# A causal convolution of 31 taps in a hybrid mixer: half of its channels moved from VectorE to TensorE

## The chip, the cores and the metric

The kernel runs on one core of one Trainium2 chip. The metric is the device time of one execution in microseconds (us), the median of the runs listed below. The engines of a core work side by side and meet only at semaphores: TensorE (PE in the profile, PEld its weight loads), VectorE (DVE), ScalarE (ACT), GpSimd (POOL) and SyncE (SP).

## What is computed

The program is one block with attention, a state space model and retrieved experts, and then two layers of a second block: a feed-forward network, four mixers side by side, an output projection, another feed-forward network. The change lies in one of the four mixers, a causal depthwise convolution over 512 tokens, which runs once in each of the two layers:

```
C_CHANNELS = 256
C_KERNEL = 31

def conv_mixer(u, w_dw, b_dw, g_norm):
    a, gate = jnp.split(u, 2, axis=-1)
    h = a * jax.nn.sigmoid(gate)
    h = lax.conv_general_dilated(h, w_dw.astype(h.dtype), window_strides=(1,),
                                 padding=[(C_KERNEL - 1, 0)],
                                 dimension_numbers=('NWC', 'WIO', 'NWC'),
                                 feature_group_count=C_CHANNELS) + b_dw
    return jax.nn.silu(rmsnorm(h, g_norm))
```

Each channel is gated, and its token t becomes the sum over j of tap j times the gated value 30 - j tokens back, plus a bias. Then the 256 channels of a token are normalized together.

## The kernel before

Channels lie on the 128 partitions and tokens along the rows, so that the 256 channels are two halves, m = 0 and 1, of 128 partitions by 512 tokens. `CU` holds four arrays of 128x512: the values of both halves (0 and 1) and their gates (2 and 3), which four projections `cu` bring. `H[:, m]` is the gated half m with 32 columns of zeros in front, `AC[:, m]` the result. `ve_conv` does all taps on VectorE: one tensor_scalar for tap 0 with the bias (L3534), then 30 scalar_tensor_tensor of 128x512 (L3537), each `AC = H shifted by j * tap j + AC`; after every fourth tap the generator yields.

A projection multiplies the normalized input (`XH` and `XL`, its upper and lower part) with a weight that is also split in two (`wlast`, `wtwo`): ScalarE writes the upper part (L355), VectorE the lower (L365), and TensorE makes three products in fp32r for each one that is wanted (`three`, L374 to L376). ScalarE or VectorE takes the result from PSUM (L3378, L3386, L3417 or L3444).

The stage is written as generators, one for each strand and engine: `p` the 18 projections, `c` the convolution, `x` the scores of the index, `y` the search for the largest scores (VectorE only, L3634 and L3636), `h` the heads' norms, `g` the decays. A function, `order1`, merges them into a fixed order of turns that is the same for every engine:

```
| p0 | p1 c0 c1 | p2 c2 c3 | p3 c4 c5 | p4 c6 c7 | p5 x0 x1 | p6 c8 x2 x3
| p7 c9 x4 y0 x5 h0 | p8 c10 x6 y1 x7 h1 | p9 c11 x8 y2 x9 | p10 c12 x10 y3 x11
| p11 c13 y4 y5 | p12 c14 y6 y7 | p13 c15 y8 y9 | p14 c16 y10 y11 g0
| p15 c17 y12 y13 g1 | y14 ... y17 p16 c18 y18 g2 | y19 ... y22 p17 c19 y23
```

The projections are p0 `cu` 0, p1 `cu` 2, p2 and p3 `iq`, p4 `ik`, p5 and p6 `cu` 1 and 3, p7 `aqk`, p8 `av`, p9 and p10 `cq`, p11 `ckv`, p12 `kpe`, p13 `bg`, p14 `bv`, p15 `br`, p16 `bq`, p17 `bk`. VectorE does the taps of half 0 in c0 to c7, those of half 1 in c8 to c15, three or four in a step. An x step is two products of TensorE for the index (L3575), two activations that take them (L3589) and two sums on VectorE (L3618, L3620); two PSUM banks are used in turn for them, so that the third product of a turn waits for the first activation. In c8 ScalarE does the sigmoid of the second gate (L3506) ahead of the activations of x2. In c16 ScalarE squares `AC` (L3511), in c17 TensorE sums the squares (L3492), in c18 and c19 VectorE makes a diagonal of the roots (L3553), and later TensorE spreads them with one fp32 product (L3499). g0 is one small product (L3683), taken by VectorE (L3692). Every engine works through its own instructions in order. PSUM has 8 banks; the projections take five of them in turn (0 to 4), the index 5 and 6, the small sums 7.

Of the kernel before, what the change touches and what calls it, by code (L numbers as in the profile page):

```python
# [13 lines left out]
ALU = mybir.AluOpType  # L14
# [29 lines left out]
def bc(ap, pos, n):  # L44
# [8 lines left out]
                         "xvar", "xsd", "hvar", "hsd", "hsq", "dsd", "drstd", "dsq", "dss", "csq", "css", "csd", "dhv", "dhs",  # L53
                         "bsq", "bhv", "bhs"),
          "quarters": ("m1", "n5", "n7", "m2", "n6", "m3", "n4", "sxh", "syh", "szh", "swh", "sxl", "syl", "szl", "swl", "s4", "t", "u2", "silu1", "silu2",
                       "traw", "thi", "tlo"),
          "operands": ("qn", "kn", "kT", "xM", "xTM", "xMT", "xHM", "xLM", "kv0", "SI", "dt", "mag", "gsub", "gexp", "gg",
                       "xn", "index", "gelu", "act", "topped")}
SHARED = {event: name for name, events in SHARED.items() for event in events}
# [3110 lines left out]
class Mixer:  # L3170
# [132 lines left out]

    def pe_proj1(self):
        k, l, XH, XL = self.k, self.l, self.XH, self.XL
        pe_opening(k, ("cu", l, 0), self.norm, XH, XL, 0, 5)
        yield
        pe_proj(k, ("cu", l, 2), XH, XL, 0, 5)
        yield
        for m in range(2):  # L3310
            pe_proj(k, ("iq", l, m), XH, XL, 0, 5)
            yield
        pe_proj(k, ("ik", l), XH, XL, 0, 5)
        self.pe_tokens("iw", 64, 8)
        yield
        for m in (1, 3):
            pe_proj(k, ("cu", l, m), XH, XL, 0, 5)
            yield
        pe_tok(k, ("aqk", l), 512, XH, XL, AT4, 0, 5)
        yield  # L3320
        pe_tok(k, ("av", l), 256, XH, XL, AT4, 0, 5)
        yield
        for m in range(2):
            pe_proj(k, ("cq", l, m), XH, XL, 0, 5)
            yield
        pe_proj(k, ("ckv", l), XH, XL, 0, 5)
        yield
        pe_proj(k, ("kpe", l), XH, XL, 0, 5)
        self.pe_latents()
        self.pe_tokens("kp", 32, 32)  # L3330
        yield
        pe_proj(k, ("bg", l), XH, XL, 0, 5)
        yield
        for key in ("bv", "br"):
            pe_tok(k, (key, l), 256, XH, XL, AT4, 0, 5)
            yield
        pe_proj(k, ("bq", l), XH, XL, 0, 5)
        yield
        pe_proj(k, ("bk", l), XH, XL, 0, 5)

    def pe_latents(self):

# [138 lines left out]

    def pe_conv(self):
        k, pe, at, l = self.k, self.k.pe, self.k.at, self.l
        for _ in range(17):
            yield
        pe.wait_ge(*at("csq", l))
        o = k.open(7, 8, "css", l)
        for i in range(4):  # L3490
            for j in range(2):
                last = pe.e.matmul(o[:, i:i + 1], self.csq[:, j, 128 * i:128 * i + 128], k.ones[:, 0:1],  # L3492
                                   start=j == 0, stop=j == 1)
        last.then_inc(*pe.up("css", l))
        for _ in range(3):
            yield
        o = k.open(7, 8, "crow", l)
        pe.wait_ge(*at("cdiag", l))
        pe.e.matmul(o, k.ones[:, :], self.crs, start=True, stop=True).then_inc(*pe.up("crow", l))  # L3499

    def ac_conv(self):
        k, ac, at, l = self.k, self.k.ac, self.k.at, self.l
        a = ac.e.activation
        for m in range(2):
            ac.wait_ge(*at("pj", ("cu", l, 2 + m)))
            a(self.CU[:, 2 + m, :], self.CU[:, 2 + m, :], ACT.Sigmoid).then_inc(*ac.up("cgate", l, m))  # L3506
            for _ in range(8):
                yield
        ac.wait_ge(*at("conv", l, 1))
        ac.wait_ge(*at("dss", l))  # L3510
        a(self.csq, self.AC, ACT.Square).then_inc(*ac.up("csq", l))  # L3511
        yield
        yield
        ac.wait_ge(*at("cvar", l))
        a(self.CR, self.CR, ACT.Sqrt).then_inc(*ac.up("csd", l))
        for _ in range(3):
            yield
        for j in range(2):
            ac.wait_ge(*at("cn", l, j))
            a(self.YC[:, j, :], self.YC[:, j, :], ACT.Silu).then_inc(*ac.up("yc", l, j))  # L3520

    def ve_conv(self):
        k, ve, v, at, l = self.k, self.k.ve, self.k.ve.e, self.k.at, self.l
        v.memset(self.H[:, :, 0:32], 0.0)
        for m in range(2):
            ve.wait_ge(*at("pj", ("cu", l, m)))
            ve.wait_ge(*at("cgate", l, m))
            ve.after().tensor_tensor(self.H[:, m, 32:544], self.CU[:, m, :], self.CU[:, 2 + m, :],
                                     ALU.mult).then_inc(*ve.up())
            for j in range(31):  # L3530
                wc = k.col(f"cw{l}", 31 * m + j)
                src = self.H[:, m, 2 + j:2 + j + 512]
                if j == 0:
                    ve.after().tensor_scalar(self.AC[:, m, :], src, wc, k.col(f"cb{l}", m), ALU.mult,  # L3534
                                             ALU.add).then_inc(*ve.up())
                else:
                    ve.after().scalar_tensor_tensor(self.AC[:, m, :], src, wc, self.AC[:, m, :], ALU.mult,  # L3537
                                                    ALU.add).then_inc(*ve.up())
                if j == 30:
                    ve.note("conv", l, m)  # L3540
                if j % 4 == 3 or j == 30:
                    yield
# [923 lines left out]
```

## Time and profile before

| | us |
|---|---|
| runs | 3800.92, 3802.94, 3808.05 |
| median | 3802.94 |
| the profiled execution | 3804.55 |
| its span, first to last instruction | 3803.3 |
| outside the span | 1.25 |
| TensorE busy in the span | 3610.9 |
| VectorE busy | 2725.6 |
| ScalarE busy | 1543.3 |

The page of the profile gives busy time by engine; the timeline lists instructions in order of time, with the idle time ahead of them and what ended it; the chain follows the execution back from its last instruction, at each step to what released it; the table of stretches gives the busy time of each engine between two times, and the granted clock of TensorE as a share of full speed. In the first of the two layers the stage lies at about 1964 to 2145 us, in the second at about 3072 to 3254 us; the rows below are mostly of the second.

### The profile page before, as it was taken

To read this page: it belongs to the slowest core of one execution; us is meant where nothing else is said; L and a number is where in the kernel's file an instruction comes from. 1 tells how busy PE (TensorE), PEld (TensorE's weight loads), DVE (VectorE), ACT (ScalarE), POOL (GpSimd) and SP (SyncE) were. 2 spreads that over 40 slices of the span, in tenths; PEclk is the share of its full clock that TensorE was granted. 3 is DMA by queue.
4 is the path that set the end of the run, shared out by engine and by line. 5 is a ranking of instruction groups with operands and counts; after the bars stand their busy time and mean duration, and the time that the engine had idled before them with its cause. 6 is when DMAs were issued, how large, how long until landed. Compare 5 with 4: busy or idle time off the path is not lost.

```text
span 3803.3 us, 54158 instructions
## 1 busy us (share of the span) xinstructions
PE 3610.9 (95%) x21058; PEld 3173.5 (83%) x21058; DVE 2725.6 (72%) x4630; ACT 1543.3 (41%) x2744; POOL 982.3 (26%) x970
## 2 busy tenths in 40 slices
PE   9879999999999999999999689999999999689999
PEld 7767899988888888899877568998899877468997
DVE  5645899988788888688367935873687378746863
ACT  3254333444333333444333334443444343344442
POOL 8510012211445545045000100550154000101530
PEclk9679999999999999999999899999999998799999
DMA  3003288899999999456322103653365221013652
GB/s 131 12 1 94 89 257 269 268 320 331 365 379 382 396 393 388 152 162 172 120 62 72 36 1 94 177 162 120 91 187 163 89 73 55 20 39 109 188 153 72
DMA packets 296767, 631.83 MB, mean 166 GB/s; under 512 B 22256, under 2 KB 161680, under 8 KB 296384
## 3 DMA queue, kind: packets, MB, share of 16 engines
q1 hardware_dynamic: 249184, 456.30, 35.1%
q0 software_dynamic: 47232, 171.99, 15.5%
q8 instruction: 167, 2.74, 0.3%
q14 instruction: 88, 0.72, 0.1%
q10 hardware_dynamic: 96, 0.08, 0.0%
HBM read 574.54 MB, written 53.74 MB: 165 GB/s over the span
## 4 chain that ended last, share of the span: by engine, by line
PE 78%; DVE 8%; DMA 2%; ACT 2%; issue 1%; POOL 0%; DVEq 0%; SPq 0%; ACTq 0%; POOLq 0%
PE ps L374 24%; PE ps L375 23%; PE ps L376 23%; DVE arena L3537 1%; PE ps L2070 1%; PE ps L3075 1%; DVE arena L3636 1%; PE ps L607 1%; DVE st L3634 1%; PE ps L3103 1%; PE ps L3078 1%; DVE wlast L365 1%; DMA wraw<-in_ut 1%; PE ps L3085 0%; PE ps L3575 0%
## 5 line engine op out<-in xcount | busy, mean ns | idle before, releaser
L374 PE MATMUL ps<-XH,wlast 128*128 128x256 f32 (+3 forms) x2032 | 673.3, 331 | 17.7 <-DVE XL L654 12.6
L375 PE MATMUL ps<-XL,wlast 128*128 128x256 f32 (+3 forms) x2032 | 658.6, 324 | 0.0
L376 PE MATMUL ps<-XH,wlast 128*128 128x256 f32 (+3 forms) x2032 | 658.2, 324 | 0.0
L365 DVE TENSOR_TENSOR wlast<-wraw,wlast 128x1024 fp32r<-128x1024 f32 x310 | 378.9, 1228 | 228.1 <-ACT wlast L355 227.2
L355 ACT ACTIVATE wlast<-wraw 128x1024 fp32r<-128x1024 f32 x310 | 325.9, 1057 | 289.9 <-PE ps L376 223.6
L374 PEld LDWEIGHTS ps<-XH,wlast 128*128 128x128 f32 x2032 | 390.6, 192 | 41.3 <-issue 20.7
L376 PEld LDWEIGHTS ps<-XH,wlast 128*128 128x128 f32 x2032 | 390.0, 192 | 16.0
L375 PEld LDWEIGHTS ps<-XL,wlast 128*128 128x128 f32 x2032 | 390.8, 192 | 14.8
L365 DVE TENSOR_TENSOR wtwo<-wraw,wtwo 128x1024 fp32r<-128x1024 f32 x164 | 200.7, 1226 | 188.6 <-ACT wtwo L355 188.5
L2155 POOL DMA_INDIRECT arena<-in_u,arena x128 | 149.1, 1165 | 586.4 <-DVE arena L2256 431.8
L2155 POOL DMA_INDIRECT arena<-in_v,arena x128 | 226.3, 1768 | 205.2 <-DVE X L2279 101.4
L355 ACT ACTIVATE wtwo<-wraw 128x1024 fp32r<-128x1024 f32 x164 | 173.3, 1057 | 227.6 <-PE ps L376 168.1
L2844 DVE TENSOR_TENSOR wlast<-wraw,wlast 128x1024 fp32r<-128x1024 f32 x144 | 197.6, 1372 | 78.6 <-ACT wlast L2734 61.5
L374 PE MATMUL ps<-XH,wtwo 128*128 128x384 f32 (+3 forms) x584 | 217.2, 372 | 2.4 <-DVE XL L654 2.4
L375 PE MATMUL ps<-XL,wtwo 128*128 128x384 f32 (+3 forms) x584 | 210.1, 360 | 0.0
L376 PE MATMUL ps<-XH,wtwo 128*128 128x384 f32 (+3 forms) x584 | 209.3, 359 | 0.0
L2095 ACT ACTIVATE arena<-ps 128x384 f32<-128x384 f32 x128 | 63.0, 492 | 340.2 <-PE ps L376 339.1
L374 PE MATMUL ps<-wlast,AH 128*128 128x512 f32 x504 | 196.1, 389 | 0.0
L376 PE MATMUL ps<-wlast,AL 128*128 128x512 f32 x504 | 196.1, 389 | 0.0
L375 PE MATMUL ps<-wlast,AH 128*128 128x512 f32 x504 | 196.1, 389 | 0.0
L374 PE MATMUL ps<-wlast,TT 128*128 128x512 f32 x448 | 174.7, 390 | 2.3 <-DVE arena L2913 2.3
L2977 POOL DMA_DIRECT2D arena<-in_ffn_gu x72 | 62.5, 868 | 440.5 <-DMA arena<-in_ffn_gu 440.5
(543 smaller groups left out, 9522.0 us busy)
## 6 DMA issues: line engine op xcount, KB each, us to landing
wraw<-in_ut SPq DMA_DIRECT2D x128, 512.0 KB, 5.1
wraw<-in_v SPq DMA_DIRECT2D x128, 512.0 KB, 7.0
wraw<-in_ffn_gu SPq DMA_DIRECT2D x104, 512.0 KB, 4.4
wraw<-in_ffn_down SPq DMA_DIRECT2D x88, 512.0 KB, 3.5
arena<-in_ffn_gu SPq DMA_DIRECT2D x72, 512.0 KB, 5.8
arena<-in_ffn_gu POOLq DMA_DIRECT2D x72, 512.0 KB, 5.6
wraw<-in_w_in SPq DMA_DIRECT2D x58, 512.0 KB, 3.8
acts<-arena SPq DMA_DIRECT2D x128, 192.0 KB, 5.5
```

Of the source, the lines that this page charges most:

```text
L355: ac.e.activation(W.items[n][7], W.rawof(n), ACT.Copy).then_inc(*ac.up("whi", n))
L365: ve.e.tensor_tensor(W.items[n][8], W.rawof(n), W.items[n][7], ALU.subtract).then_inc(*ve.up("wlo", n))
L374: mm(out, lh, rh, start=start, stop=False)
L375: mm(out, lh, rl, start=False, stop=False)
L376: return mm(out, ll, rh, start=False, stop=stop)
L607: pe.e.matmul(o[:, c:c + 128], k.X[:, i, j * 128:(j + 1) * 128], self.D[i], start=True, stop=True).then_inc(*pe.up("xT", n, i, "column", j))
L2070: last = pe.e.matmul(self.gate_bank[:, 128 * (t % 4):128 * (t % 4) + 128], self.O[n % self.AHEAD][:, 0, t // 2, :, t % 2], self.RH[n % sel ...
L2095: a(self.TT[c % self.STORES], k.got(("U", c))[:, 0:TOKENS], ACT.Gelu).then_inc(*ac.free((("U", c),)))
L2155: g.indirect_dma_start(out=self.RB[n % self.ROWS], out_offset=None, in_=tables[n // PICKS], in_offset=bass.IndirectOffsetOnAxis(ap=self.PL ...
L2844: ve.e.tensor_tensor(place[1], raw, place[0], ALU.subtract).then_inc(*ve.up(name + "l", *id, p))
L2977: po.e.dma_start(self.YR[p % 2], self.gu[p][:, 4:12, :], accum_op=ALU.add).then_inc(*po.dma(f"rows{p % 2}", "sy", *id, p))
L3075: pe.e.matmul(o[:, 0:nk], self.qf(2 * hp + h, i), self.kf(2 * hp + h, nk), start=True, stop=False)
```

## The change

The 31 taps of half 1 leave VectorE. A depthwise tap is a product with a diagonal matrix, so TensorE does 31 fp32 products of 128x128 (the diagonal) by 128x512 (`H` shifted by j) that add up in one PSUM bank. ScalarE makes each diagonal: a copy of the identity, scaled by the column of taps. The diagonals stand in the two arrays of `CU` that half 1 needs no more, four to an array and group, eight groups, the last of three. ScalarE makes groups 0 and 1 in c8 and group g in c(7+g); TensorE does group 0 in c9, groups 1 and 2 in c10, group g in c(8+g), up to c15. VectorE adds the bias on its way out of PSUM in c16. Bank 4 is kept for this sum, and the projections share four banks.

```diff
-        pe_opening(k, ("cu", l, 0), self.norm, XH, XL, 0, 5)
+        pe_opening(k, ("cu", l, 0), self.norm, XH, XL, 0, 4)
...
+    def diagonal(self, j):
+        n = j % 4
+        return self.CU[:, 1 + 2 * (j // 4 % 2), 128 * n:128 * n + 128]
+
     def pe_conv(self):
         k, pe, at, l = self.k, self.k.pe, self.k.at, self.l
-        for _ in range(17):
-            yield
+        for _ in range(9):
+            yield
+        o = k.open(4, 5, "taps", l)
+        for g in range(8):
+            pe.wait_ge(*at("diagonals", l, g))
+            for j in range(4 * g, min(4 * g + 4, 31)):
+                last = pe.e.matmul(o, self.diagonal(j), self.H[:, 1, 2 + j:514 + j], start=j == 0, stop=j == 30)
+            last.then_inc(*pe.up("taps", l, g))
+            if g != 1:
+                yield
+        yield
...
-            for _ in range(8):
+            for n in range(8):
+                if m:
+                    for g in (0, 1) if n == 0 else (n + 1,) if n < 7 else ():
+                        ac.wait_ge(*at("halfgate", l))
+                        if g > 1:
+                            ac.wait_ge(*at("taps", l, g - 2))
+                        for j in range(4 * g, min(4 * g + 4, 31)):
+                            last = a(self.diagonal(j), k.ident[:, :], ACT.Copy, scale=k.col(f"cw{l}", 31 + j))
+                        last.then_inc(*ac.up("diagonals", l, g))
                 yield
...
+            if m:
+                ve.note("halfgate", l)
+                for _ in range(8):
+                    yield
+                ve.wait_ge(*at("taps", l, 7))
+                v.tensor_scalar(self.AC[:, 1, :], k.got("taps", l), k.col(f"cb{l}", 1), None,
+                                ALU.add).then_inc(*ve.free(("taps", l)))
+                ve.note("conv", l, 1)
+                break
             for j in range(31):
-                wc = k.col(f"cw{l}", 31 * m + j)
+                wc = k.col(f"cw{l}", j)
```

The other projections of the stage go from five banks to four in the same way. Now the order of instructions at three places. In these rows L3496 is a tap's product, L3527 a diagonal, L3519 and L3619 are the lines that were L3506 and L3589, L3605 was L3575; `quarters_ac` is ScalarE's signal that diagonals are ready, `step_ve` VectorE's that the gated half is.

ScalarE, turn p6 (the sigmoid, then the activations of x2 and x3):

```order
-L3589 ACTIVATE arena<-ps 128x256 [waits ix_pe] x2
-L3589 ACTIVATE arena<-ps 128x256 [waits sc_ve,ix_pe] x2
-L355 ACTIVATE wtwo<-wraw 128x1024 [waits d_wraw0]
-L3506 ACTIVATE arena<-arena 128x512 [waits free_ve]
-L3589 ACTIVATE arena<-ps 128x256 [waits sc_ve,ix_pe] x4
+L3619 ACTIVATE arena<-ps 128x256 [waits ix_pe] x2
+L3619 ACTIVATE arena<-ps 128x256 [waits sc_ve,ix_pe] x2
+L355 ACTIVATE wtwo<-wraw 128x1024 [waits d_wraw0]
+L3519 ACTIVATE arena<-arena 128x512 [waits free_ve]
+L3527 ACTIVATE arena<-ident,cols 128x128 [waits step_ve]
+L3527 ACTIVATE arena<-ident,cols 128x128 x7
+L3619 ACTIVATE arena<-ps 128x256 [waits sc_ve,ix_pe] x4
```

Eight diagonals and a wait for VectorE stand between the sigmoid and the four activations that free the index's banks.

TensorE, turn p8 (after the last product of `av`, ahead of x6 and the next projection):

```order
 L375 MATMUL ps<-wlast,XH 128x256
 L376 MATMUL ps<-wlast,XL 128x256
-L3575 MATMUL ps<-arena 128x384 [waits free_ac] x4
+L3496 MATMUL ps<-arena 128x512 [waits quarters_ac]
+L3496 MATMUL ps<-arena 128x512 x3
+L3496 MATMUL ps<-arena 128x512 [waits quarters_ac]
+L3496 MATMUL ps<-arena 128x512 x3
+L3605 MATMUL ps<-arena 128x384 [waits free_ac] x4
 L374 MATMUL ps<-XH,wlast 128x512 [waits wlo_ve]
```

Groups 1 and 2, eight products, stand ahead of the index's products; groups 0 and 3 to 6 stand alike in the turns p7 and p9 to p12.

TensorE, turn p13 to p14 (`bg` in `wtwo`, then `bv` in `wlast`):

```order
 L375 MATMUL ps<-XL,wtwo 128x512
 L376 MATMUL ps<-XH,wtwo 128x512
-L374 MATMUL ps<-wlast,XH 128x256 [waits wlo_ve,free_ac]
+L3496 MATMUL ps<-arena 128x512 [waits quarters_ac]
+L3496 MATMUL ps<-arena 128x512 x2
+L374 MATMUL ps<-wlast,XH 128x256 [waits wlo_ve,free_ve,free_ac]
```

The last group stands between `bg` and `bv`, and `bv` now also waits until VectorE has taken `bg` from its bank.

## Rows read from the trace of the kernel before

**Rows 1.** Page, part 1: busy us by engine.

```profile
PE 3610.9 (95%) x21058; PEld 3173.5 (83%) x21058; DVE 2725.6 (72%) x4630; ACT 1543.3 (41%) x2744; POOL 982.3 (26%) x970
```

**Rows 2.** Stretches: times, length, busy us (instructions) by engine, granted clock, DMA.

```profile
3110.00:3197.00 87.00, 84.47 (x379) 65.63 (x378) 65.63 (x114) 32.43 (x56) 1.73 (x3) 0.88 0.26 71
3197.00:3254.00 57.00, 42.19 (x270) 37.26 (x269) 54.12 (x121) 13.47 (x20) 0.00 (x0) 0.89 0.10 28
2002.00:2088.00 86.00, 82.95 (x380) 64.70 (x379) 65.86 (x114) 32.70 (x56) 1.73 (x3) 0.90 0.25 68
```

**Rows 3.** The chain that ended last, second layer: start, us, engine, line.

```profile
3187.82 0.56 PE ps L3358 x4
3196.82 0.69 DVE arena L3444
...
3253.47 2.04 PE ps L3499 x2
```

**Rows 4.** Timeline of TensorE: start, us, line, operands, count; fp32, then fp32r.

```profile
3260.59 1.88 PE L3830 MATMUL ps<-arena 128*128 128x512 f32 x4
3262.31 0.60 PE L475 MATMUL ps<-ident,arena 128*128 128x128 f32 x4
...
3231.72 0.39 PE L376 MATMUL ps<-XH,wtwo 128*128 128x512 f32 x1
3231.95 0.39 PE L374 MATMUL ps<-XH,wtwo 128*128 128x512 f32 x1
```

**Rows 5.** One line, the taps: count, duration ns min/median/max.

```profile
L3537 DVE SCALAR_TENSOR_TENSOR arena<-arena,cols x120: 750/752/754, 1967.1 to 3199.1; 128x512 f32<-128x512 f32 x120
```

**Rows 6.** Timelines of ScalarE and VectorE around c8, and ScalarE's 128x128 instructions.

```profile
3108.50 0.63 ACT L3506 ACTIVATE arena<-arena 128x512 f32<-128x512 f32 x1 [1.89 <-DVE arena L3444]
3109.03 0.64 ACT L3589 ACTIVATE arena<-ps 128x256 f32<-128x256 f32 x2
...
3109.16 0.69 DVE L3528 TENSOR_TENSOR arena<-arena 128x512 f32<-128x512 f32 x1 [0.69 <-ACT arena L3506]
...
3061.01 2.26 ACT L632 ACTIVATE XH<-ps,cols 128x128 fp32r<-128x128 f32 x8 [2.27 <-PE ps L607]
...
3273.08 0.40 ACT L3996 ACTIVATE wlent<-arena 128x128 f32<-128x128 f32 x1
```

**Rows 7.** Timelines of TensorE and ScalarE: the index's products and their activation.

```profile
3109.45 0.97 PE L3575 MATMUL ps<-arena 32*128 32x256 f32 x4 [1.75 <-ACT arena L3589]
...
2001.31 0.97 PE L3575 MATMUL ps<-arena 32*128 32x256 f32 x4 [3.04 <-ACT arena L3589]
...
3132.33 0.92 PE L3575 MATMUL ps<-arena 32*128 32x384 f32 x4
3133.82 1.29 PE L3575 MATMUL ps<-arena 32*128 32x384 f32 x4 [0.57 <-ACT arena L3589]
...
3133.27 0.87 ACT L3589 ACTIVATE arena<-ps 128x384 f32<-128x384 f32 x2 [0.18 <-PE ps L3575]
```

**Rows 8.** Timelines after the projection `bg`, VectorE, TensorE, ScalarE.

```profile
3196.82 0.68 DVE L3444 COPY arena<-ps 16x512 f32<-16x512 f32 x1 [4.80 <-PE ps L376]
3213.56 0.74 DVE L3692 TENSOR_SCALAR arena<-ps,cols 128x512 f32<-128x512 f32 x1
3232.50 0.68 DVE L3444 COPY arena<-ps 128x512 f32<-128x512 f32 x1
...
2087.57 0.68 DVE L3444 COPY arena<-ps 16x512 f32<-16x512 f32 x1 [1.72 <-PE ps L376]
...
3208.78 1.09 PE L3683 MATMUL ps<-arena 16*128 16x512 f32 x2 [0.49 <-DVE st L3470]
...
3232.20 1.06 ACT L355 ACTIVATE wtwo<-wraw 128x1024 fp32r<-128x1024 f32 x1 [5.29 <-PE ps L376]
```

**Rows 9.** TensorE after an idle time, and the stretch that begins there.

```profile
3091.75 0.56 PE L3358 MATMUL ps<-ident,arena 8*128 8x8 f32 x4 [3.15 <-ACT arena L3401]
...
3092.00:3096.00 4.00, 4.00 (x14) 3.22 (x14) 3.82 (x6) 1.14 (x2) 0.00 (x0) 0.61 0.06 23
```

More of the change, by code:

```diff
@@ L55 @@
           "quarters": ("m1", "n5", "n7", "m2", "n6", "m3", "n4", "sxh", "syh", "szh", "swh", "sxl", "syl", "szl", "swl", "s4", "t", "u2", "silu1", "silu2",
-                       "traw", "thi", "tlo"),
+                       "traw", "thi", "tlo", "taps", "diagonals"),
           "operands": ("qn", "kn", "kT", "xM", "xTM", "xMT", "xHM", "xLM", "kv0", "SI", "dt", "mag", "gsub", "gexp", "gg",
@@ L3305, in pe_proj1 @@
         k, l, XH, XL = self.k, self.l, self.XH, self.XL
-        pe_opening(k, ("cu", l, 0), self.norm, XH, XL, 0, 5)
+        pe_opening(k, ("cu", l, 0), self.norm, XH, XL, 0, 4)
         yield
-        pe_proj(k, ("cu", l, 2), XH, XL, 0, 5)
+        pe_proj(k, ("cu", l, 2), XH, XL, 0, 4)
         yield
         for m in range(2):
-            pe_proj(k, ("iq", l, m), XH, XL, 0, 5)
+            pe_proj(k, ("iq", l, m), XH, XL, 0, 4)
             yield
-        pe_proj(k, ("ik", l), XH, XL, 0, 5)
+        pe_proj(k, ("ik", l), XH, XL, 0, 4)
         self.pe_tokens("iw", 64, 8)
@@ L3316, in pe_proj1 @@
         for m in (1, 3):
-            pe_proj(k, ("cu", l, m), XH, XL, 0, 5)
+            pe_proj(k, ("cu", l, m), XH, XL, 0, 4)
             yield
-        pe_tok(k, ("aqk", l), 512, XH, XL, AT4, 0, 5)
+        pe_tok(k, ("aqk", l), 512, XH, XL, AT4, 0, 4)
         yield
-        pe_tok(k, ("av", l), 256, XH, XL, AT4, 0, 5)
+        pe_tok(k, ("av", l), 256, XH, XL, AT4, 0, 4)
         yield
         for m in range(2):
-            pe_proj(k, ("cq", l, m), XH, XL, 0, 5)
+            pe_proj(k, ("cq", l, m), XH, XL, 0, 4)
             yield
-        pe_proj(k, ("ckv", l), XH, XL, 0, 5)
+        pe_proj(k, ("ckv", l), XH, XL, 0, 4)
         yield
-        pe_proj(k, ("kpe", l), XH, XL, 0, 5)
+        pe_proj(k, ("kpe", l), XH, XL, 0, 4)
         self.pe_latents()
@@ L3331, in pe_proj1 @@
         yield
-        pe_proj(k, ("bg", l), XH, XL, 0, 5)
+        pe_proj(k, ("bg", l), XH, XL, 0, 4)
         yield
         for key in ("bv", "br"):
-            pe_tok(k, (key, l), 256, XH, XL, AT4, 0, 5)
+            pe_tok(k, (key, l), 256, XH, XL, AT4, 0, 4)
             yield
-        pe_proj(k, ("bq", l), XH, XL, 0, 5)
+        pe_proj(k, ("bq", l), XH, XL, 0, 4)
         yield
-        pe_proj(k, ("bk", l), XH, XL, 0, 5)
+        pe_proj(k, ("bk", l), XH, XL, 0, 4)
     def pe_latents(self):
```

## The prediction

> **What bounds the kernel now.** I read the page's busy times first: TensorE is busy 95% of the span, VectorE 72%, ScalarE 41% [rows 1]. That is an average over many stages, so the second reading is the table of stretches around the two places where the change lies. From the end of the third product wait of turn p6 to the end of `bg` (p13), 87 us in the second layer, TensorE is busy 84.47 us and VectorE 65.63 us; in the first layer it is 82.95 and 65.86 of 86 us [rows 2]. So in the turns where the 28 first products would go, TensorE has 2.5 to 3 us of idle time, and VectorE has 20 to 21. The timeline says the same at the end of this stretch: VectorE sits idle 4.80 us (1.72 us in the first layer) until the last product of `bg` lets it copy [rows 8]. The chain agrees: it runs on TensorE up to 3196.8 us, then on VectorE, with the search, up to 3253.47 us, where TensorE takes over with L3499 [rows 3]; VectorE is busy 54.1 of those 57 us and TensorE 42.2 [rows 2]. The reader is to see two regimes: **TensorE sets the pace in p7 to p13, VectorE from p14 on**. Of VectorE's 31 taps of half 1, 28 lie in or ahead of the first regime and only the last three, in c15, in the second.
>
> **The change part by part**, for one layer, in the second layer's times.
>
> 1. Products. The only 128x512 fp32 products in a row are L3830: four records start at 3260.59 and the next line starts at 3262.31, so a record takes 0.43 us [rows 4]. L3499 is one instruction in a layer and stands in the chain with x2 [rows 3], so an fp32 product is two records, and a product costs 0.86 us, against 0.23 us from start to start for an fp32r product of the same size [rows 4]. Its weight load runs beside the product ahead. Groups 0 to 6 are 28 products ahead of the end of `bg`: 28 x 0.86 = **24.1 us**, all on TensorE's path. The bounds: at full clock not less; at half clock all of them would take 48 us. I take full clock, as the L3830 rows, and keep part of the distance for the range.
>
> 2. The wait in c8. ScalarE must now wait until VectorE has gated half 1 (L3528 ends at 3109.85 [rows 6]) and then make eight diagonals, before the activation of x2 that frees a bank for TensorE. No row has this instruction. From below, eight ScalarE instructions of 128x128 out of PSUM take 2.26 us [rows 6]; from above, eight times the 0.40 us of L3996, which reads and writes SBUF as a diagonal does [rows 6], is 3.2 us. Since neighbours overlap a little I take 2.4 us. The activation then starts at about 3109.9 + 2.4 = 3112.3 instead of 3109.03 [rows 6], and TensorE's product behind it, which already waits 1.75 us [rows 7], waits for **3.25 us** more (3.1 to 4.1). Behind it stands the whole of p7. VectorE loses nothing: its three taps and L3534, which stood in this turn, are gone.
>    The Trainium skill, page "ScalarE: Activation LUTs", section "What ACT_TABLE_LOAD costs", prices an activation at 186 ns plus 0.833 ns per element, 93 ns more with a pointer operand, less 93 ns for neighbours that overlap; that would be 0.29 us each at 128 elements, 2.3 us for eight, and 0.1 us less than the sum has.
>
> 3. The wait in c9. Group 2's diagonals wait for group 0's products, and the activations of x4 wait behind them. Before, TensorE's second pair starts 1.49 us after the first (3132.33 to 3133.82), its activation 0.94 us after it [rows 7]. Now four diagonals (1.2 us) and the latency stand there: about 1.85 us, so **0.4 us** more. In c10 to c14 the diagonals are made while TensorE does four or eight products (3.4 or 6.9 us), and hide under them; uncovered they would cost 1.2 us a turn, 6 us in all.
>
> 4. The end of VectorE's part. Between the copy of `bg` (3196.82) and that of `bq` (3232.50) VectorE has no idle time worth naming. It loses three taps of 0.75 us [rows 5] at 0.78 us from start to start, 2.3 us, and gains one instruction out of PSUM, 0.74 us like L3692 [rows 8]: 1.6 us less work. But TensorE gets group 7 behind `bg`, 3 x 0.86 = 2.6 us, and the end of `bq` was only 0.3 us ahead of VectorE's copy (ScalarE is released by it at 3232.20 [rows 8]). TensorE's wait of 0.49 us ahead of L3683 [rows 8] goes, so `bq` ends 2.1 us later and the copy starts at 3234.3: **1.8 us later**, not 1.6 earlier. VectorE's saving is lost in a new wait, and what comes after the copy is unchanged. The added wait of `bv` for VectorE's copy of `bg` (0.7 us) hides under group 7's 2.6 us; without that cover it would be 0.7 us.
>
> 5. The clock. After an idle time of 3.15 us TensorE was granted 0.61 of full speed in the next 4 us [rows 9], that is, mostly the lower level, 1.2 GHz: 4 x 0.39 = 1.6 us lost. The wait of c8 grows from 1.75 to 5.0 us in the second layer, and I add **1.6 us**; in the first it was 3.04 us already [rows 7], and I add nothing.
>
> The other parts have one answer: four banks instead of five cost nothing, since each bank's former user is taken by the time it is needed, except as in 4; the 31 steps that VectorE loses in c8 to c14 give nothing, because it waits for TensorE there; SyncE's queue and GpSimd's are not touched.
>
> Sum: 24.1 + 3.25 + 0.4 + 1.8 = 29.5 us a layer, 59.1 for two, 60.7 with the clock. From the profiled execution, 3804.55, this is 3865.2; that execution is 1.6 us above the median of the runs, so I predict **3864 us**.
>
> **The rivals.**
>
> A. VectorE is the bound (faster). If VectorE and not TensorE set the pace in p7 to p13, 62 taps of 0.78 us would leave the path and two instructions of 0.74 us come: -47 us, 3758. It decides when TensorE's idle time in the stretch exceeds what is added, 24 us. For it: VectorE is in the chain from 3196.8 us on [rows 3]. Against it, before that: TensorE's idle time there is 2.5 us, VectorE's 21 [rows 2]. 4%.
>
> B. TensorE has hidden room (slower, by little). In the second layer's stretch weight loads are busy 65.63 of 87 us [rows 2]. If the rest, 21.4 us, could take products, only 24.1 - 21.4 = 2.7 us of item 1 would remain: 8.2 us a layer, 3821. Against it, projections' products start 0.23 us after one another (3231.72, 3231.95 [rows 4]) with no hole between them. 4%.
>    This is the reading of the Trainium skill, page "Perfetto Trace Analysis", section "Identifying the Most-Contended Engine", that matmul busy time is no good measure and weight-load busy time is. By that rule the change would cost a quarter of what I forecast; the start-to-start times decide against it.
>
> C. The clock stays up. In the stretch the granted clock is 0.88 and 0.90 [rows 2]; at a lower level of half speed this is 12% of 87 and 10% of 86 us lost, 10 and 9 us. Seven dense groups among the index's thin products may keep it at 2.4 GHz. If all of it came back: 3864 - 19 = 3845. Part of this is likely. 20% for more than 8 us of it.
>
> D. The clock falls more. A share of the products at the lower level costs its length again: half of them 13 us a layer, 3890. For it: the turns get a longer idle time in c8, and the clock already falls after the index's turns. Against: L3830 ran at 0.43 us right behind other fp32 products. 17% for more than 8 us.
>
> **How the numbers follow.** Forecast within 8 us: 54%; C 20%, D 17%, B 4%, A 4%, and 1% that the time stays within 0.2%. The range goes to C's full end and most of D's: 3843 to 3888, which leaves out about 15%. A measurement of this kernel can tell about 0.2%, 8 us, from no change. Faster is A, 4%; same 1%; slower 95%.
>
> **What would show it.** In the profile after: L3496 with 124 records of about 0.43 us from start to start; L3537's line, now L3567, x60; L3527 x62 near 0.39 us; the stretch from p7 to the end of `bg` 28 us longer, with TensorE still over 95% busy and VectorE idle for 20 us more each time; an idle time of about 5 us ahead of TensorE's index product in c8 (6.3 in the first layer), ended by ScalarE; VectorE waiting some 3 us for `bq`. The prediction is wrong if the product's records are closer than 0.43 us, if the clock in the stretch is well off 0.88 to 0.90, or if a diagonal takes longer than 0.40 us so that the groups no longer cover them.

## The result, and the profile after

| | before | after |
|---|---|---|
| median of 4 runs, us | 3801.93 | 3856.88 |
| lowest to highest, us | 3793.45 to 3808.05 | 3847.47 to 3863.41 |
| span of the profiled execution, us | 3803.3 | 3857.1 |

The change makes the kernel slower: ratio 1.0151, 95% interval 1.0137 to 1.0166, that is 52 to 63 us by the ratio, and 55 us between the two medians; the forecast was +60.7. Of all executions in this document two were far slower than the rest (12597 us, the first kernel of experiment 8, and 17355 us, the first of experiment 9), and the ratios leave them out. The page's first part now reads (busy us by engine, to be held against [rows 1]):

```profile
PE 3662.2 (95%) x21182; PEld 3190.9 (83%) x21182; DVE 2687.8 (70%) x4570; ACT 1563.4 (41%) x2806; POOL 983.0 (25%) x970
```

TensorE has 124 instructions and 51 us more, VectorE 60 fewer and 38 us less. The same stretches as in [rows 2], from just behind the copy of `cu` 3 to just behind that of `bg` (first layer, then second layer); columns as there:

```profile
1993.26:2107.69 114.43, 109.10 (x434) 75.75 (x435) 45.62 (x86) 42.32 (x89) 2.81 (x3) 0.91 0.19 53
3137.36:3247.94 110.58, 105.09 (x433) 73.88 (x434) 45.38 (x86) 42.17 (x89) 2.81 (x3) 0.94 0.20 53
```

The reader is to see that 87 and 86 us have become 110.6 and 114.4, and that VectorE's busy time in them fell from 65.6 and 65.9 us to 45.4 and 45.6: the 20 us went straight into its idle time, and so did the added length of the stretch (in the second layer it idles 65.2 us instead of 21.4). The granted clock is higher than before, 0.94 instead of 0.88 in the second layer and 0.91 instead of 0.90 in the first. Three lines of the changed kernel (count, duration in ns, minimum, median and maximum):

```profile
L3496 PE MATMUL ps<-arena x124: 590/592/1061, 2021.3 to 3249.7; 128*128 128x512 f32 x124
L3527 ACT ACTIVATE arena<-ident,cols x62: 384/392/402, 1993.0 to 3239.4; 128x128 f32<-128x128 f32 x62
L3567 DVE SCALAR_TENSOR_TENSOR arena<-arena,cols x60: 750/752/755, 1958.4 to 3128.6; 128x512 f32<-128x512 f32 x60
```

62 products are 124 records: an fp32 product is two. TensorE's timeline (start, us, line, operands, count, idle time ahead and what ended it) gives their pace, and the places of the two added waits:

```profile
1995.76 1.48 PE L3605 MATMUL ps<-arena 32*128 32x256 f32 x4 [5.24 <-ACT arena L3619]
...
3135.03 0.70 PE L3605 MATMUL ps<-arena 32*128 32x256 f32 x4
3140.02 1.48 PE L3605 MATMUL ps<-arena 32*128 32x256 f32 x4 [4.29 <-ACT arena L3619]
...
3168.72 0.91 PE L3605 MATMUL ps<-arena 32*128 32x384 f32 x4
3170.53 1.28 PE L3605 MATMUL ps<-arena 32*128 32x384 f32 x4 [0.90 <-ACT arena L3619]
...
3184.83 7.03 PE L3496 MATMUL ps<-arena 128*128 128x512 f32 x16
3191.79 0.92 PE L3605 MATMUL ps<-arena 32*128 32x384 f32 x4
...
3200.12 3.60 PE L3496 MATMUL ps<-arena 128*128 128x512 f32 x8
3203.64 1.13 PE L3605 MATMUL ps<-arena 32*128 32x512 f32 x4
```

Eight products (16 records) take 6.96 us from their start to the next line's, 3184.83 to 3191.79, and four take 3.52: 0.87 to 0.88 us each. Where a projection's products follow, as behind groups 5 and 6, the next line starts sooner: four products take 3.04 and 3.14 us there in the second layer (3226.59 to 3229.63, 3238.53 to 3241.67), 0.76 to 0.79 each. The wait in c8 has grown to 4.29 us [rows 7: 1.75], in the first layer to 5.24 [rows 7: 3.04]. What ScalarE and VectorE do there (columns alike), against [rows 6] and [rows 8]:

```profile
3135.87 0.63 ACT L3519 ACTIVATE arena<-arena 128x512 f32<-128x512 f32 x1 [2.72 <-DVE arena L3444]
3137.26 2.44 ACT L3527 ACTIVATE arena<-ident,cols 128x128 f32<-128x128 f32 x8 [0.76 <-DVE arena L3549]
3139.61 0.63 ACT L3619 ACTIVATE arena<-ps 128x256 f32<-128x256 f32 x2
...
3135.14 0.69 DVE L3444 COPY arena<-ps 128x512 f32<-128x512 f32 x1 [0.74 <-PE ps L376]
...
3247.74 0.68 DVE L3444 COPY arena<-ps 16x512 f32<-16x512 f32 x1 [5.75 <-PE ps L376]
...
3285.16 0.69 DVE L3444 COPY arena<-ps 128x512 f32<-128x512 f32 x1 [3.24 <-PE ps L376]
```

Sigmoid, wait for the gated half, eight diagonals, only then the activation. And VectorE now waits for TensorE at both later copies: 5.75 us for `bg` [rows 8: 4.80] and 3.24 for `bq`, for which it did not wait before. The chain, whose one line of shares for 3130 to 3310 us reads

```profile
by line: PE ps L374 19.5%; PE ps L375 18.7%; PE ps L376 18.6%; PE ps L3496 14.9%; PE ps L3605 5.8%; DVE arena L3666 4.2%; DVE st L3664 3.9%; ACT arena L3527 1.7%; ACT arena L3619 1.3%; issue 1.1%; PE ps L3512 1.1%; PE ps L3505 1.1%; PE ps L
```

has the products as its fourth item, 14.9% of 180 us = 26.8 us, and the diagonals with 1.7%, 3.1 us.

**A ledger.** The program outside the two stages is the same in all kernels, and it doesn't take the same time in every execution. So I cut each profiled execution at VectorE's copies: `cu` 0, `cu` 3, `bg`, `bq`, and the diagonal (L3553, now L3583). Us, first layer / second layer:

| kernel | ahead | cu 0 to cu 3 | cu 3 to bg | bg to bq | bq to diagonal | between layers | behind |
|---|---|---|---|---|---|---|---|
| before | 1964.4 | 35.3 / 35.3 | 87.9 / 89.0 | 35.7 / 35.7 | 20.1 / 20.1 | 929.1 | 550.7 |
| after | 1955.6 | 35.3 / 36.1 | 116.4 / 112.6 | 37.4 / 37.4 | 20.1 / 20.1 | 934.2 | 551.8 |

The stages are 30.2 us longer in the first layer and 26.1 in the second. Of the 26.1, 0.8 lie between the copies of `cu` 0 and `cu` 3, where the prediction has no term; the cause isn't known. The remaining -8.8 + 5.1 + 1.1 us lie in unchanged instructions; over all profiled executions of this study the part ahead took from 1948.9 to 1971.8 us.

### The profile page after: what moved, and what is told of

Same layout as the page of the kernel before. It is cut to its first block, busy times and chain, and to the rows that moved or that the text cites. A ratio compares the mean times of both kernels' runs of the same rounds, so it can differ in the third digit from the quotient of the medians.

```text
span 3857.1 us, 54409 instructions
## 1 busy us (share of the span) xinstructions
PE 3662.2 (95%) x21182; PEld 3190.9 (83%) x21182; DVE 2687.8 (70%) x4570; ACT 1563.4 (41%) x2806; POOL 983.0 (25%) x970
## 4 chain that ended last, share of the span: by engine, by line
PE 82%; DVE 5%; DMA 2%; ACT 2%; issue 1%; POOL 0%; DVEq 0%; ACTq 0%; POOLq 0%; SPq 0%
PE ps L374 24%; PE ps L375 24%; PE ps L376 24%; PE ps L3496 1%; PE ps L2070 1%; PE ps L3075 1%; PE ps L607 1%; PE ps L3078 1%; PE ps L3103 1%; DVE arena L3567 1%; PE ps L3605 1%; DMA wraw<-in_ut 1%; DMA arena<-in_u,arena 0%; DVE wlast L365 0%; PE ps L3085 0%
## 5 line engine op out<-in xcount | busy, mean ns | idle before, releaser
L374 PE MATMUL ps<-wlast,TT 128*128 128x512 f32 x448 | 174.8, 390 | 3.0 <-DVE arena L2913 3.0
L375 PE MATMUL ps<-wlast,TT 128*128 128x512 f32 x448 | 174.4, 389 | 0.0
```

The lines of the kernel that those rows point to most:

```text
L374: mm(out, lh, rh, start=start, stop=False)
L375: mm(out, lh, rl, start=False, stop=False)
```

## The experiments

All ratios are to the kernel before, timed in the same series, with 95% intervals. "Stage" is from the copy of `cu` 0 to the diagonal.

**1. Does VectorE's time matter at all?** The kernel before without VectorE's taps 1 to 30 of half 1.

```diff
+                if m and j:
+                    if j == 30:
+                        ve.note("conv", l, m)
+                    if j % 4 == 3 or j == 30:
+                        yield
+                    continue
```

> The kernel before, with taps 1 to 30 of half 1 left out on VectorE and nothing in their place (the output of half 1 is its tap 0 and the bias). Theory (TensorE sets the pace from p7 to bg, VectorE's taps there are free): the stretch from VectorE's copy of cu 3 to its copy of bg stays at 88 and 89 us; from there to the copy of bq at most 0.8 us are gained, since TensorE's bq is the next late thing. In all 0 to 2 us: 3800 to 3804, a ratio of 1.000. Rival A (VectorE sets the pace): 60 taps of 0.78 us leave the path, 47 us, 3756, ratio 0.988.

3796.52 us, ratio 0.9992 [0.9980, 1.0005]. From `cu` 3 to `bg` 86.0 / 87.6 us (before 87.9 / 89.0), from `bg` to `bq` 34.8 (35.7). That is 1.9 and 1.5 us less up to `bg`, where the theory said none, and 0.8 to 0.9 behind it. Rival A falls: 22.5 us a layer less work of VectorE (30 taps of 0.75) shorten the stage by at most 2.8 us.

**2. Is it the products' price?** The same 31 products and waits, but `H` and the diagonals in 16-bit, so that a product is one pass.

```diff
-        return self.CU[:, 1 + 2 * (j // 4 % 2), 128 * n:128 * n + 128]
+        return self.CU[:, 1 + 2 * (j // 4 % 2), 128 * n:128 * n + 64].bitcast(HF)
...
-                last = pe.e.matmul(o, self.diagonal(j), self.H[:, 1, 2 + j:514 + j], start=j == 0, stop=j == 30)
+                last = pe.e.matmul(o, self.diagonal(j), self.H[:, 1, :].bitcast(HF)[:, 2 + j:514 + j], start=j == 0, stop=j == 30)
...
-            ve.after().tensor_tensor(self.H[:, m, 32:544], self.CU[:, m, :], self.CU[:, 2 + m, :],
+            H = self.H[:, 1, :].bitcast(HF)[:, 32:544] if m else self.H[:, m, 32:544]
+            ve.after().tensor_tensor(H, self.CU[:, m, :], self.CU[:, 2 + m, :],
```

> The changed kernel, with diagonals and gated half 1 in fp16 instead of fp32, so that a product is one record instead of two of 0.43 us (the taps and values lose precision). Theory (the cost is the length of the fp32 products on TensorE's path): at 0.23 us a product, 28 products are 17.6 us shorter in each layer up to bg, and group 7 takes 1.7 us off the way to bq: 19 us a layer, 39 in all, so 18 us above the kernel before, ratio about 1.005. Rival (the cost is the handshake with ScalarE, not the products): the stretch stays near 116 and 113 us, ratio 1.015.

3835.00 us, ratio 1.0095 [1.0076, 1.0113], 36 us above the kernel before where the theory said 18. The stage says more: `cu` 3 to `bg` 99.9 / 99.9 us, 16.5 and 12.7 less than after. Its instructions (count, ns):

```profile
L3496 PE MATMUL ps<-arena x62: 377/379/390, 2014.3 to 3211.0; 128*128 128x512 f16 x62
```

62 records instead of 124, four products in 0.97 us. The 28 products ahead of `bg` cost about 18 us less; the stage got that or less back (17.7 and 14.6 us in all, where 19 was said). What kept the rest isn't shown; the clock differed too. Between the layers and behind, unchanged instructions took 934.7 and 557.5 us, 12 us more than before, and ahead of the first stage 15.5 us less, so this one execution can't say where the total missed.

**3. Are the diagonals hidden?** One diagonal to a group instead of four, used by all its products (the sum is then not the convolution).

```diff
-                last = pe.e.matmul(o, self.diagonal(j), self.H[:, 1, 2 + j:514 + j], start=j == 0, stop=j == 30)
+                last = pe.e.matmul(o, self.diagonal(j - j % 4), self.H[:, 1, 2 + j:514 + j], start=j == 0, stop=j == 30)
...
-                        for j in range(4 * g, min(4 * g + 4, 31)):
+                        for j in (4 * g,):
```

> The changed kernel, with one diagonal made for each group and used by all its products (the sum is then not the convolution). Theory: in c8 two diagonals instead of eight, 6 x 0.29 = 1.7 us off TensorE's wait; in c9 one instead of four, 0.3 us off; in all 2.0 us a layer, 4 us, 3853. If ScalarE's making of diagonals also held TensorE in c10 to c14, up to 5 x 0.87 = 4.4 us a layer more would go, 3844.

3848.53 us, 1.0128 [1.0093, 1.0163]; `cu` 3 to `bg` 113.2 / 109.9 us, 3.2 and 2.7 less than after, where the theory said 2.0. The wait ahead of the third x product falls from 5.24 and 4.29 us to 3.32 and 2.54, so 1.8 to 1.9 us of it were six diagonals, 0.3 each; the wait in c9 falls from 0.90 to 0.57 us, the 0.3 of the theory. The rest, 0.9 and 0.6 us, isn't located. So the 19 diagonals of c10 to c14 hide but for at most that, not for the 4.4 us of the other theory.

**4. What do four banks cost alone?** The kernel before with the projections in banks 0 to 3.

```diff
-        pe_proj(k, ("bg", l), XH, XL, 0, 5)
+        pe_proj(k, ("bg", l), XH, XL, 0, 4)
```

> The kernel before, with four PSUM banks instead of five for the projections, that alone. Theory: no cost, 0 to 1 us; between VectorE's copies of cu 3 and bg 88 and 89 us as before, and 35.7 us from there to bq (bv waits 0.7 us for VectorE's copy of bg, which has no cover here: up to 0.7 us a layer). Rival (part of the change's cost is the lost bank): over 3 us a layer.

3810.08 us, 1.0019 [1.0003, 1.0035]. `cu` 3 to `bg` is 88.0 / 87.6 us, not longer than before: no cost there. `bg` to `bq` is 37.5 instead of 35.7, more than the 0.7 that the theory allowed, and there TensorE's timeline has a wait that [rows 8] doesn't:

```profile
3198.48 0.35 PE L374 MATMUL ps<-wlast,XH 128*128 128x256 f32 x1 [0.82 <-issue]
```

`bv` waits 0.82 us for VectorE's copy of `bg`; the 48 products of `bq` and `bk` then took 14.0 us instead of 12.8, at a granted clock of 0.78 instead of 0.87. After the change group 7 stands in this place (3247.54 to 3249.72) and `bv` follows it without a wait.

**5. Are the products on the path one by one?** Each issued twice, into the same bank (the sum is then twice the convolution's).

```diff
+                pe.e.matmul(o, self.diagonal(j), self.H[:, 1, 2 + j:514 + j], start=j == 0, stop=False)
-                last = pe.e.matmul(o, self.diagonal(j), self.H[:, 1, 2 + j:514 + j], start=j == 0, stop=j == 30)
+                last = pe.e.matmul(o, self.diagonal(j), self.H[:, 1, 2 + j:514 + j], start=False, stop=j == 30)
```

> The changed kernel with each of the 31 fp32 products of a tile issued twice, one after the other, into the same accumulator (its second half of channels then holds twice the sum, so what follows is computed on other numbers). Nothing else of the order, of ScalarE's work or of the waits changes. The theory, that each product is work of TensorE on the path that sets the end and costs 0.86 to 0.88 us: 31 x 0.87 = 27.0 us a layer less what of it now lies in TensorE's waits (the wait of about 5 us before the third x product lies behind a chain of the other engines that starts with the last products, so little of it), 24 to 27 us a layer, 48 to 54 us in all, some 3908 us. The rival, that the waits at steps 8 and 9 absorb the added work (TensorE is late by something else): under 20 us a layer, below 3895 us.

The stages are 235.5 / 232.3 us, after 209.2 / 206.3: **+26.2 and +26.0** for 31 products, 0.84 us each, inside the theory's 24 to 27. The whole, 3927.19 us, 1.0344 [1.0324, 1.0365], is 70 us above after, not 52, and 19 above the theory's 3908; in the profiled execution 12.3 us of that lie ahead of the first stage, 1.3 between the layers and 4.8 behind, in instructions that no kernel here changes.

**6. Is the wait in c8 the order's?** Step c8 behind x2 and x3. (The expectation calls it a search step; it is the step of the convolution with the sigmoid and the diagonals, and nothing else of the turn moves.)

```diff
-                turn = "pcxyxhg"
+                turn = "pxxch" if done["p"] == 6 else "pcxyxhg"
```

> The changed kernel with step 8 (the second search step) issued behind the two x products of its turn instead of ahead of them, so that the gated product's copies and sums of ScalarE and VectorE stand ahead of what step 8 waits for; the group of cache products of that turn comes with the next one. The theory, that what TensorE waits for before the third x product (4.9 us of the changed kernel's rows from the copy of the third product to the third x product, 1.7 before) is the order at this place: the stretch falls by 3 to 4.5 us a layer, 6 to 9 us in all, some 3848 us. The rival, that TensorE has no such room and the wait only moves to step 8 itself: within 2 us of the changed kernel.

3847.96 us, 1.0135 [1.0108, 1.0162]. TensorE's timeline at the third x product of that turn, first layer, then second:

```profile
1993.95 0.97 PE L3605 MATMUL ps<-arena 32*128 32x256 f32 x4 [0.53 <-ACT arena L3619]
...
3132.33 0.97 PE L3605 MATMUL ps<-arena 32*128 32x256 f32 x4 [0.47 <-ACT arena L3619]
```

The theory's time was 3848. 5.24 and 4.29 us have become 0.53 and 0.47, and `cu` 3 to `bg` is 108.6 / 106.5, 7.8 and 6.1 us less than after. That is more than the wait (4.7 and 3.8): without it the granted clock in the next turn stays up, 1.00 here and 0.90 after. Stretches of the first layer from about the end of the index's products to the first group, this kernel, then the changed one:

```profile
1995.00:2017.43 22.43, 21.90 (x97) 18.14 (x97) 7.82 (x10) 9.63 (x21) 0.80 (x1) 1.00 0.45 118
```

```profile
1997.18:2021.30 24.12, 24.12 (x98) 19.75 (x97) 5.87 (x6) 6.48 (x12) 1.37 (x1) 0.90 0.34 88
```

So the wait of c8 costs itself and a lower clock behind it: these two stretches show 1.7 us of that, and the ledger leaves 3.1 and 2.3 us beyond the waits.

**7. Where had VectorE room before?** The stretch from `bq` to the diagonal is VectorE's search alone (20.1 us). Kernel before, three y steps moved from there into turn p7; then the same idea on the changed kernel, with experiment 6's edit and all 27 y steps ahead of p17.

```diff
-                turn = "pcxyxhg"
+                turn = "pcyyyxyxhg" if done["p"] == 7 else "pcxyxhg"
...
-                turn = "yyyypcyhg"
+                turn = "yyyypcyhg" if done["p"] == 16 else "ypcyhg"
```

> The kernel before with three of the y steps (the search's last steps) moved from behind the last product into the turn of the eighth product, where TensorE is the one that the others wait for; nothing of the work changes. The theory, that VectorE has room there (its idle time of some microseconds per turn) and that the stretch behind the last product, 20.1 us a layer, is its chain alone: 20.1 falls to about 11.2 us a layer (three steps of 2.9 to 3.0 us), -8.9 us a layer, -18 us in all, some 3782 us. The rival, that VectorE's room there is smaller than the steps moved (the steps then delay the products): under 3 us a layer of gain, above 3793 us.

3790.68 us, 0.9980 [0.9964, 0.9996]. `bq` to the diagonal fell to 11.0 us as said, and the stage from 179.0 / 180.1 to 171.8 / 171.9. Of these 15.5 us 5 to 8 came out in the time, which lies between the theory's 3782 and the rival's 3793. The stretches behind the diagonals were longer, 934.1 and 557.4 us instead of 929.1 and 550.7, with the same instructions. The table of stretches, 60 to 80 us behind each diagonal, before and then this kernel:

```profile
2203.37:2223.37 20.00, 18.69 (x98) 12.84 (x97) 7.03 (x19) 6.93 (x27) 1.59 (x5) 0.98 0.01 1
3312.63:3332.63 20.00, 18.69 (x98) 12.88 (x97) 6.97 (x19) 6.89 (x27) 1.64 (x5) 0.98 0.01 1
```

```profile
2201.24:2221.24 20.00, 20.00 (x74) 13.72 (x73) 4.87 (x14) 6.32 (x25) 1.84 (x5) 0.63 0.00 1
3307.17:3327.17 20.00, 20.00 (x74) 13.70 (x73) 4.87 (x14) 6.32 (x25) 1.83 (x5) 0.63 0.00 1
```

The granted clock is 0.63 there instead of 0.98, and TensorE does 74 instructions in 20 us instead of 98. The kernel after had 0.60 at this place in the first layer and 0.95 in the second, which fits its 934.2 and 551.8 us.

```diff
-                turn = "pcxyxhg"
+                turn = "pxxchg" if done["p"] == 6 else "pcyyyyxyxhg" if done["p"] == 7 else "pcyxyxhg"
...
-                turn = "pcyyhg"
+                turn = "pcyyyhg"
...
-                turn = "yyyypcyhg"
+                turn = "yypcyhg"
```

> The changed kernel with both reorderings: the second search step behind two x products, and the y steps spread over the turns in which VectorE, now free of the second half's taps, has room; none but the last two remain behind the last product. The theory, that the change bought room on VectorE which the order did not use: -4.5 us of the wait before the third x product and -12 to -20 us of the stretch behind the last product, a layer, less what the steps delay: 3807 to 3825 us, which is still above the kernel before. The rival, that VectorE's room is in the wrong place (the steps stand in the way of its copies): above 3840 us.

3804.86 us, 1.0025 [1.0014, 1.0037]: 52 us below after and 2 below the lower end of what was expected. The stages are 189.3 / 187.9 us instead of 209.2 / 206.3, and between the layers and behind it took 922.6 and 542.8 us. The two are not the same work as before: y23 to y26, four steps of the search, stand behind the diagonal in all kernels so far, and here ahead of it.

**8. The same order for all.** This last order on the kernel before, and on that of experiment 1.

> The kernel before (31 taps of each half on VectorE, five banks) with the same order of steps as the changed kernel reordered (second search step behind two x products, all 27 y steps ahead of the last product's, three to a turn). Nothing of the work changes. The theory on the layer: VectorE, which idles about 5 us in this stretch in the kernel before reordered, is its limit, so the stage stays near that kernel's 172 us a layer, while what stood behind the last product (11 us) now stands ahead of it. The theory on the clock, that the long stretches behind a layer's diagonal (929 and 551 us before, 934 and 557 in the kernel before reordered, 922.6 and 542.8 in the changed kernel reordered) depend on how long TensorE idles at the diagonal (20, 11 and 5 us): they come at 922 to 925 and 543 to 546, and the whole at about 3775 us. The rival, that these differences are chance of the one execution or due to the products: 929 to 935 and 551 to 557, the whole at about 3795 us.

3792.97 us, 0.9974 [0.9963, 0.9986]. The total of 3775 was missed: the stage is 182.9 / 182.8 us, not 172. The theory took the stage of experiment 7's first kernel, which has 23 y steps ahead of the diagonal, for one with 27: VectorE is busy 166.1 us in it instead of 152.9 (first layer), and is now late for everybody. TensorE's timeline at g0:

```profile
2109.47 2.04 PE L3683 MATMUL ps<-arena 16*128 16x512 f32 x2 [17.64 <-DVE st L3470]
```

Between the layers 919.6 and behind 541.3 us, shorter as the theory said. But its cause isn't shown: four y steps no longer stand there (23 of 27 lay ahead of the diagonal before), VectorE is busy 569.6 us between the layers instead of 582.5, and this takes TensorE's wait ahead of L3075 from 4.42 to 0.47 us; the granted clock is 0.98 there instead of 0.97. Idle time at the diagonal can't be the cause alone, since experiment 7's first kernel has 3.4 us of it, the kernel before 12.9, and it had the lower clock.

> The same order once more, with VectorE freed of the second half's taps (30 of 31 are left out, so the second half of channels is not the convolution) and no products in their place: the bound of what freeing VectorE can bring where the order uses it. The theory: the stage is the changed kernel's reordered one, 189 us a layer, without its products (24 to 27 us of TensorE's time), 162 to 165 us; against the kernel before reordered some 8 us a layer less; the whole 16 to 20 us below the kernel before with steps spread, some 3757 us. The rival, that freeing VectorE brings nothing whatever the order (TensorE alone is the limit): within 4 us of the kernel before with steps spread.

3762.61 us, 0.9886 [0.9870, 0.9903]; stages 169.7 / 164.3 us. That is 30 us below the kernel with steps spread, where the theory said 16 to 20, and the stage of the first layer is 5 us above its 165. Three kernels, two orders (the rows and columns come from different series, so that the ratios compare better than the times):

| us (ratio) | order before | steps spread |
|---|---|---|
| taps on VectorE | (1) | 3793.0 (0.9974) |
| taps left out | 3796.5 (0.9992) | 3762.6 (0.9886) |
| products on TensorE | 3856.9 (1.0151) | 3804.9 (1.0025) |

Freeing VectorE is worth nothing clear of the noise in the first column and 30 us in the second (33 by the ratios). The products cost 60 us in the first, with their waits, and 42 in the second by the times, 53 by the ratios; the two stages together differ by 61 and 43 us.

**9. Something in between?** Steps spread, 8 or 16 products on TensorE, 23 or 15 taps and one add on VectorE (N is 2 or 4).

```diff
-        for g in range(8):
-            pe.wait_ge(*at("diagonals", l, g))
+        for g in range(8):
+            if g < N:
+                pe.wait_ge(*at("diagonals", l, g))
...
-                ve.wait_ge(*at("taps", l, 7))
-                v.tensor_scalar(self.AC[:, 1, :], k.got("taps", l), k.col(f"cb{l}", 1), None,
+                        ve.wait_ge(*at("taps", l, N - 1))
+                        ve.after().tensor_tensor(self.AC[:, 1, :], self.AC[:, 1, :], k.got("taps", l),
```

> A split of the second half's taps: 8 of the 31 as TensorE's products into the accumulator, the other 23 on VectorE as before, spread evenly over its eight steps, and one more add of VectorE (0.75 us) that takes the accumulator; the reordered steps. The theory, that each stretch's stage is the longer of two loads, VectorE's (182.8 us a layer with 0 products) and TensorE's (167 with 0 products in the kernel with the taps off, 189 with 31): VectorE has 7 operations less, 7 x 0.75 = 5.3 us, so 177.5 us a layer, TensorE 167 + 8 x 0.7 = 172.6; the stage 177 to 178, some 10 us in all below the kernel before with steps spread, 3783 us. The rival, that products cost their 0.87 us whatever waits there (the loads add): 183 to 185 us a layer, above 3792 us.

> The same split with 16 products on TensorE and 15 taps and the add on VectorE. The theory of the longer load: VectorE 182.8 - 15 x 0.75 = 171.5, TensorE 167 + 16 x 0.7 = 178.3 us a layer; the stage 178 to 180, about that of 8 products, 3783 to 3787 us: the best split lies between them near 11. The rival of loads that add: 183 to 187 us a layer, above 3792 us.

3804.58 us, 1.0010 [0.9994, 1.0026], and 3793.48 us, 0.9987 [0.9973, 1.0001]; stages 183.5 / 189.3 and 184.1 / 186.8 us, none below the 182.9 of no products. The theory of the longer load, 177 to 180 us, fell; the rival's 183 to 185 and 183 to 187 us are what came, but for 189.3. With 8 products TensorE has a new wait:

```profile
2098.30 0.55 PE L374 MATMUL ps<-wlast,XH 128*128 128x256 f32 x1 [9.23 <-issue]
```

This is `bv`, which waits 9.2 us for a bank that VectorE, busy without a gap here, has not copied yet: the fifth bank, given to the sum, is missed now (the kernel before with the same order has no such wait, but 17.6 us at g0). It isn't wholly an added one: with the 2.8 us at g0 TensorE waits 12.0 us here, and 10.6 + 3.5 in the second layer, against 17.6 and 20.1 with no products. So its waits shrink by some 6 us, less than eight products cost. Whether a split with a fifth bank would gain wasn't tried.

## Why the prediction was right, and where it was not

| step of the prediction | forecast | measured, layer 1 / 2 |
|---|---|---|
| 1. 28 products ahead of the end of `bg` | 24.1 | 25.4 / 23.7 |
| 2. c8: copy of `cu` 3 to the third x product | +3.25 | +3.2 / +3.2 |
| 3. c9: first to second pair of x | +0.4 | +0.3 |
| 4. `bg` to `bq` | +1.8 | +1.8 / +1.7 |
| 5. clock | 0 / +1.6 | +1.7 / -3.8 (an estimate, below) |
| the stage | 29.5 / 31.1 | 30.2 / 26.1 |

The measured rows don't add up to the last one: in the first layer the slow group 6, 1.7 us, is in steps 1 and 5, and in the second 0.8 us lie ahead of `cu` 3.

**Step 1** held in price and in place. The price is in the rows: 0.87 us a product, two records each, where the four records of L3830 had said 0.86. The place is in experiments 2 and 5: products of one pass give back 12.7 to 16.5 us, a second set of products costs 26 us more. One group ran slower: group 6 of the first layer, 4.83 us at a granted clock of 0.65, against 3.14 at 1.00 in the second.

```profile
2096.36:2101.19 4.83, 4.83 (x10) 2.05 (x9) 1.23 (x1) 3.04 (x6) 0.00 (x0) 0.65 0.04 6
3238.53:3241.67 3.14, 3.14 (x11) 1.46 (x9) 0.91 (x1) 3.03 (x6) 0.00 (x0) 1.00 0.00 0
```

**Step 2.** Eight diagonals took 2.44 us where 2.4 was taken. The Trainium skill, page "ScalarE: Activation LUTs", section "What ACT_TABLE_LOAD costs", gives an estimate of 2.3; the trace agrees within 0.15 us. From the copy of `cu` 3 to the third product it is 4.88 us (3135.14 to 3140.02), and 1.67 before. The idle time itself came out shorter than the 5.0 and 6.3 us that were said, 4.29 and 5.24, because the pair of x2 ahead of it stands later against the copy. Experiments 3 and 6 show the mechanism: fewer diagonals shorten this wait, the other order removes it.

**Step 3** is 1.81 us from pair to pair (3168.72 to 3170.53), 1.49 before.

**Step 4.** The size holds, and VectorE's wait for `bq` is the 3.24 us that "some 3" meant. Experiment 4 prices the cover that the prediction named: without group 7 `bv` waits 0.82 us for the copy of `bg`, forecast 0.7, and the clock falls behind it. That four banks "cost nothing" is right for the changed kernel and only as long as TensorE is the late one: with VectorE late the same wait is 9.2 us (experiment 9).

**Step 5 failed**, in sign for the second layer. At its own place the loss came: from the third product of c8 to the end of p7 the second layer takes 25.2 us (3140.02 to 3165.19) where it took 22.9 (3109.45 to 3132.33), 2.3 more where 1.6 was said; the first layer takes 25.5 instead of 24.5, 1.1 more where nothing was said. What the step put at nothing is the clock in the rest of the stretch. The last 27 products of `bg`, second layer, before and after:

```profile
3188.32:3196.82 8.50, 8.50 (x27) 6.77 (x27) 3.53 (x9) 2.17 (x3) 0.00 (x0) 0.66 0.24 64
```

```profile
3241.67:3247.74 6.07, 6.07 (x27) 4.86 (x26) 0.32 (x1) 0.01 (x1) 0.00 (x0) 1.00 0.29 86
```

The first layer has 8.41 us at 0.66 before and 6.07 at 1.00 after. From the last pair of x to the copy of `bg`, groups 5 and 6 taken off, the time fell by 5.6 us in the second layer and 3.9 in the first. The same 27 products ran at 1.00 in both layers of each kernel that has the groups in this order (after, experiments 2, 3 and 6), and without groups (before, experiments 1 and 4) at 0.66 to 0.77 in five of six layers and at 1.00 in one. So rival C was at work in both layers, at 4 to 6 us and not its 9 to 10. That the groups are what holds the clock up fits all this; no run separates them from what else differs.

An estimate for the whole stretch, with a lower level of half speed: (1 - 0.88) x 87 = 10.4 us were lost before and (1 - 0.94) x 110.6 = 6.6 after in the second layer; 8.6 and 10.3 in the first. That is -3.8 and +1.7 us. In the second layer 27.75 (steps 1 to 3) less 3.8 is 23.95, measured 23.6 from `cu` 3 to `bg`; in the first 27.75 + 1.7 is 29.45, measured 28.4. Why the layers differ isn't settled.

**The idle time** of VectorE was to grow by 20 us each time; it grew by 44 in the second layer, since the longer stretch is idle time for it too.

**The rivals.** A fell with experiment 1. B fell with the start-to-start times and experiment 5: weight loads are busy 73.9 of 110.6 us, and still a second set of products cost 0.84 us each. The Trainium skill, page "Perfetto Trace Analysis", section "Identifying the Most-Contended Engine", names the busy share of weight loads, beside the share of peak operations, as the measure of how near TensorE is to its limit. By that share alone this engine would be a third idle; the measurement decides against it here. D did not come as a whole: only group 6 of the first layer ran at the lower clock, for 1.7 us.

**The total** is 7 us below the forecast and within its range. About 4.4 us of that are the stages (56.3 of 60.7), most of it step 5 (+1.6 said, -2.1 by the estimate above); the rest can't be told from what unchanged instructions do from run to run.

## What to carry to other kernels

Before work moves off an engine, find who ends last in each turn where the work stands, not who is busy over the span; and ask whether the order uses the room that it makes, since the same freed 22 us a layer were worth 2 to 3 us of the stage in one order, nothing clear of the noise in the time, and 15 us in another. Here moving steps of the search alone beat the kernel before by 0.2 to 0.3%, and of no version with products was that shown. A wait that an added step puts ahead of a buffer's release costs its own length and then clock, so put such a step behind the release.

## What the runs showed of the hardware

- The instructions ahead of the first stage, the same in every kernel, took 1948.9 to 1971.8 us in the profiled executions. The span of one execution can't tell an edit of 10 us; the ledger by stages can.
- 60 to 80 us behind a diagonal the same instructions ran at a granted clock of 0.95 to 1.00 or of 0.60 to 0.63; with the lower one the long stretch behind was 5 to 7 us longer in experiment 7's first kernel. The shorter idle time at the diagonal had the lower clock in experiment 7. What decides it is open.
- A weight load of 128x128 and a product of 128x512, fp32, are two records each of 0.19 and 0.59 us and 0.87 us a product from start to start (0.76 to 0.79 in a group of four that a projection's products follow); in 16-bit one record, 0.097 and 0.38 us, and 0.24 from start to start.
